# The mixture's scaled residual added by TensorE in the scatter's banks and normed from there tile by tile; the last layer's projection begun on its first tile

## The diff under test

The zeros that open the four banks are replaced by a product of ALPHA times the identity (a new constant) with X, so that the banks hold ALPHA times X plus the mixture at the end. DVE's four additions go away. PE signals after every second bank of the last scatter, and `norm_affine` takes its statistics and its first step from the banks, one tile after the other. In the last layer each tile is transposed and modulated by itself (`turn_tile`, `modulate_tile`), and the first two pieces of the projection go through `first_pieces`, which does three groups of the first tile before it turns the second, with 128 columns in each matmul. ACT modulates all of tile 0 and half of tile 1, DVE the other half of tile 1 and then the gate's diagonal. PE's product for the gate's rows moves behind the first pieces. The path taken when an expert has too many positions (`dense`) writes its sums to the banks as well.

```diff
...
@@ -128,6 +128,7 @@
     fr = np.linspace(1e-4, 15, 16)[None, :]
     put("zt", np.concatenate([tl, np.cos(fr * w), -np.sin(fr * w)], -1).T)
     put("tri", q < k)
+    put("alpha", ALPHA * np.eye(P))
     put("iota", np.tile(np.arange(CAP), (P, 1)))
     put("low4", np.tile(np.tril(np.ones((4, 4)), -1).reshape(1, 16), (P, 1)))
     invf = np.zeros((P, 1))
...
@@ -972,7 +972,7 @@
                 pe.wait_ge(zeros_ready, L - 1)
                 for n in range(4):
                     pe.wait_ge(evicted[n], group_uses[n])
-                    mm(banks[:, n, :], SW[:, 0:P], YS, True, False)
+                    mm(banks[:, n, :], C("alpha"), X[:, n // 2, n % 2 * 512:n % 2 * 512 + 512], True, False)
                 g = ("pos", L)
                 bank = take(pe, g)
                 pe.wait_ge(select_ready, L - 1)
@@ -1046,7 +1046,8 @@
                             x = mm(banks[:, n, :], SW[half, t * P:t * P + P], YS[half, :], False, last)
                             if last and n == 0:
                                 x.then_inc(mixture_read, 1)
-                        return x
+                            if last and n % 2:
+                                x.then_inc(m["g_sum"], 1)
 
 
                     wait_evicted(pe, ("x0", L))
@@ -1081,7 +1082,7 @@
                                            w[h][:, j, hf * 512:hf * 512 + 512], h + j == 0, h * 4 + j == 7)
                         done(x, "down")
                     evicted_until("down", evictions("down", NE - 1))
-                    scatter(True).then_inc(m["g_sum"], 1)
+                    scatter(True)
 
                 def dense():
                     for n in range(4):
@@ -1316,21 +1317,23 @@
                     release(("wo", 2, hf), ("wo", 2, hf, 1))
 
             def hyena_block():
-                turn(("h", 3), X, x_ready, 2 * 5)
+                turn_tile(("h", 3), X, 0, x_ready, 11)
+                while group_n[0] % BANKS != 4:
+                    group_n[0] += 1
+                first_pieces(("h", 3), "hin", 0, X, x_ready, 12)
                 gate_rows(3, 0)
-                turn_evicted(("h", 3))
-                for j in range(6):
+                for j in range(2, 6):
                     w = wview(("hin", 0, j))
                     for q in range(2):
-                        pair_feature(("hin", j, q), w, q * N, UT)
-                    release(("hin", 0, j), ("hin", j, 1))
+                        pair_feature(("hin", 0, j, q), w, q * N, UT)
+                    release(("hin", 0, j), ("hin", 0, j, 1))
                 hyc = piece(pe, ("hyc", 0, 1))
                 cf, sf, ci, si = (hyc[:, 512 * i:512 * i + 512].rearrange("p (t n) -> p t n", n=N) for i in range(4))
                 for o in range(2):
                     if o == 0:
                         for j in range(2):
                             for q in range(2):
-                                wait_evicted(pe, ("hin", j, q))
+                                wait_evicted(pe, ("hin", 0, j, q))
                     for cg in range(2):
                         if o == 1:
                             pe.wait_ge(z_ready, 4 * cg + 4)
@@ -1685,8 +1688,11 @@
                 mixture_input(2)
 
             def hyena_block():
+                norm_std(0)
                 wait_evicted(act, ("ada", 3, 9, "x"))
-                modulate(("h", 3), UT, 3, 0)
+                modulate_tile(("h", 3), 3, 0, 0, (0, 1))
+                norm_std(1)
+                modulate_tile(("h", 3), 3, 0, 1, (0,))
                 gate_rows(3, 0)
                 for o in range(2):
                     for cg in range(2):
@@ -1702,7 +1708,6 @@
                 block_one(l)
             attention_block()
             mixture(2)
-            norm_std(0, 1)
             hyena_block()
             mixture(3)
             norm_std(0, 1)
@@ -1822,14 +1827,14 @@
 
             norms = [0]
 
-            def half_stats(t, h):
-
-                return V.bn_stats(bn[:, t, h, :], X[:, t, h * 512:h * 512 + 512])
-
-            def stats(t, halves=(0, 1)):
+            def half_stats(t, h, src=None):
+
+                return V.bn_stats(bn[:, t, h, :], X[:, t, h * 512:h * 512 + 512] if src is None else src[h])
+
+            def stats(t, halves=(0, 1), src=None):
 
                 for h in halves:
-                    x = half_stats(t, h)
+                    x = half_stats(t, h, src)
                 link(x)
                 norms[0] += 1
                 V.bn_aggr(mv[:, t, :], bn[:, t, :, :].rearrange("p a b -> p (a b)")).then_inc(var_ready, 1)
@@ -1845,13 +1850,20 @@
                 V.tensor_scalar(dst[:, t, :], X[:, t, :], mv[:, t, 0:1], rstd[:, t:t + 1], ALU.subtract, ALU.mult)\
                     .then_inc(xn_ready, 1)
 
-            def norm_affine(t, k, halves=(0, 1)):
-
-                stats(t, halves)
+            def norm_affine(t, k, halves=(0, 1), src=None):
+
+                stats(t, halves, src)
                 dve.wait_ge(lnrow_loaded, 32 * (k + 1))
                 x = X[:, t, :]
-                link(V.scalar_tensor_tensor(out=x, in0=x, scalar=mv[:, t, 0:1], in1=lnrow[:, 0, :],
-                                            op0=ALU.subtract, op1=ALU.mult))
+                if src is None:
+                    link(V.scalar_tensor_tensor(out=x, in0=x, scalar=mv[:, t, 0:1], in1=lnrow[:, 0, :],
+                                                op0=ALU.subtract, op1=ALU.mult))
+                else:
+                    for h in range(2):
+                        half = slice(h * 512, h * 512 + 512)
+                        y = V.scalar_tensor_tensor(out=x[:, half], in0=src[h], scalar=mv[:, t, 0:1],
+                                                   in1=lnrow[:, 0, half], op0=ALU.subtract, op1=ALU.mult)
+                    link(y)
                 inverse_std(t)
                 V.scalar_tensor_tensor(out=x, in0=x, scalar=rstd[:, t:t + 1], in1=lnrow[:, 1, :],
                                        op0=ALU.mult, op1=ALU.add).then_inc(x_ready, 1)
@@ -2204,12 +2216,6 @@
                         dve.wait_ge(m["scaled"], e + 1)
                         done(V.tensor_tensor(XE, XE, sh, ALU.add), "turned")
                         done(V.tensor_tensor(YS, start("down", e), gsplit, ALU.mult), "down")
-                    dve.wait_ge(m["g_sum"], 1)
-                    for n in range(4):
-                        xs = X[:, n // 2, n % 2 * 512:n % 2 * 512 + 512]
-                        x = V.scalar_tensor_tensor(out=xs, in0=xs, scalar=ALPHA, in1=banks[:, n, :],
-                                                   op0=ALU.mult, op1=ALU.add)
-                    x.then_inc(mixture_done, 1)
 
                 def dense():
                     V.memset(ACC, 0.0).then_inc(m["pw"], 1)
@@ -2234,10 +2240,14 @@
                     for t in range(TT):
                         V.tensor_tensor(ACC[:, t, :], ACC[:, t, :], grow[:, :], ALU.mult).then_inc(m["pw"], 1)
                     dve.wait_ge(m["pw"], 3)
-                    for t in range(TT):
-                        x = V.scalar_tensor_tensor(out=X[:, t, :], in0=X[:, t, :], scalar=ALPHA, in1=ACC[:, t, :],
+                    for n in range(4):
+                        t, half = n // 2, slice(n % 2 * 512, n % 2 * 512 + 512)
+                        x = V.scalar_tensor_tensor(out=banks[:, n, :], in0=X[:, t, half], scalar=ALPHA, in1=ACC[:, t, half],
                                                    op0=ALU.mult, op1=ALU.add)
-                        x.then_inc((mixture_read, mixture_done)[t], 1)
+                        if n == 0:
+                            x.then_inc(mixture_read, 1)
+                        if n % 2:
+                            x.then_inc(m["g_sum"], 1)
 
                 wait_evicted(dve, ("rows", L, 1, 1))
                 fits = dve.value_load(flag[0:1, 0:1], min_val=0, max_val=1)
@@ -2245,9 +2255,9 @@
                     grouped()
                 with dve.Else():
                     dense()
-                dve.wait_ge(mixture_done, L - 1)
                 for t in range(TT):
-                    norm_affine(t, 2 * L + 1)
+                    dve.wait_ge(m["g_sum"], t + 1)
+                    norm_affine(t, 2 * L + 1, src=[banks[:, 2 * t + h, :] for h in range(2)])
 
             def clamp(b):
 
@@ -2400,13 +2410,13 @@
                 modulate_tile(("m", 2), 2, 24, 1, 1)
 
             def hyena_block():
+                modulate_tile(("h", 3), 3, 0, 1, 1)
                 gate_diag(3, 0)
-                modulate(("h", 3), UT, 3, 0)
                 cw = S("hyconvw")
                 for j in range(6):
                     for q in range(2):
 
-                        g = ("hin", j, q)
+                        g = ("hin", 0, j, q)
                         bank = filled(dve, g)
                         two = [(4 * j + 2 * q + c, bank[:, c * N:c * N + N]) for c in range(2)]
                         for ch, ps in two:
```

(3 more changed lines are left out.)

## The computation

```python
ALPHA = (2 * DEPTH) ** 0.25          # DEPTH = 2
def layer_norm_2(x, g, b):
    mu = xf.mean(-1, keepdims=True)
    var = jnp.square(xf - mu).mean(-1, keepdims=True)
    y = (xf - mu) * lax.rsqrt(var + LN_EPS) * g + b
# end of a layer with a mixture:   x = layer_norm_2(ALPHA * x + gate * mixture(u), g, b)
# start of the last layer:         u = x * (1 + scale) + shift;  proj = u @ hy_w_in   (1024 x 3072)
```

## Where the time went without the edit

| | |
|---|---|
| median of three runs | 2518.83 us (2517.06 to 2518.84) |
| profiled execution | 2518.36 us, span 2516.3 us |
| PE busy | 2358.8 us (94%) |
| DVE busy | 925.1 us (37%) |
| ACT busy | 353.5 us (14%) |
| DMA, mean over the span | 279 GB/s |
| chain that ended last | PE 74%, DMA 19%, DVE 3%, ACT 2% |

### Its profile

One profiled execution on the slowest core, in us unless ns is written; L12 is line 12 of the kernel. 1 busy time (PEld: TensorE's weight loads), 2 busy tenths in 40 slices (PEclk: granted clock), 3 DMA queues, 4 the chain that ended last, 5 costly groups with the idle time before them and its releaser, 6 DMA issues.

```text
span 2516.3 us, 26389 instructions
## 1 busy us (share of the span) xinstructions
PE 2358.8 (94%) x10608; PEld 1407.4 (56%) x10608; DVE 925.1 (37%) x1976; ACT 353.5 (14%) x717; POOL 31.5 (1%) x54
## 2 busy tenths in 40 slices
PE   6999999999899999999998999988889989988986
PEld 5878698458678697457654333333377543333332
DVE  5244544544544455122754111111145531111113
ACT  1211111001120110011342111111100021111111
POOL 0100000001000000000000000000000000000000
PEclk9999999999899999999998999999989989999999
DMA  8644878756247688632035999999874359999996
GB/s 306 251 162 166 318 252 281 289 178 227 84 173 288 225 301 286 232 134 84 1 144 225 409 428 428 428 428 429 364 257 176 116 227 429 429 428 429 429 429 272
DMA packets 160899, 700.91 MB, mean 279 GB/s; under 512 B 6064, under 2 KB 15536, under 8 KB 135216
## 3 DMA queue, kind: packets, MB, share of 16 engines
q1 hardware_dynamic: 158512, 691.36, 69.9%
q0 software_dynamic: 2304, 8.39, 0.9%
HBM read 694.48 MB, written 5.24 MB: 278 GB/s over the span
## 4 chain that ended last, share of the span: by engine, by line
PE 74%; DMA 19%; DVE 3%; ACT 2%; issue 1%; SPq 1%; DVEq 0%; ACTq 0%
PE banks L614 72%; DMA ring<-in_exp_w_down_dram 19%; DMA ring<-in_w_ada_dram 1%; ACT UT L1408 1%; PE banks L751 0%; DVE acc L1751 0%; PE banks L683 0%; ACT arena L1615 0%; SPq L2574 0%; DVE X L1856 0%; DVE arena L2206 0%; DVE arena L2199 0%; PE banks L1157 0%; SPq L2648 0%; PE banks L998 0%
## 5 line engine op out<-in xcount | busy, mean ns | idle before, releaser
L614 PE MATMUL banks<-ring,arena 128*64 128x512 f32 (+2 forms) x3776 | 976.2, 593 | 77.6 <-DVE arena L2206 29.2
L614 PE MATMUL banks<-UT,ring 128*128 128x256 f32 (+1 forms) x3568 | 726.4, 362 | 6.0 <-ACT UT L1408 3.0
L614 PEld LDWEIGHTS banks<-ring,arena 128*64 128x64 f32 (+1 forms) x3776 | 360.6, 147 | 657.3 <-issue 617.3
L614 PEld LDWEIGHTS banks<-UT,ring 128*128 128x128 f32 x3568 | 617.4, 192 | 89.8 <-issue 15.4
L1778 DVE SCALAR_TENSOR_TENSOR acc<-ring,cact,acc 128x512 f32<-128x512 f32 x280 | 212.7, 760 | 9.9
L2198 DVE TENSOR_TENSOR arena<-arena,banks 128x512 f32<-128x512 f32 x32 | 34.0, 1063 | 441.1 <-PE banks L614 441.1
L1588 ACT ACTIVATE arena<-banks 128x512 f32<-128x512 f32 (+1 forms) x96 | 65.2, 679 | 798.4 <-PE banks L614 759.3
L614 PE MATMUL banks<-arena 64*128 64x512 f32 (+5 forms) x768 | 151.1, 442 | 5.0 <-ACT arena L1455 2.8
L614 PEld LDWEIGHTS banks<-arena 64*128 64x128 f32 (+2 forms) x768 | 73.5, 175 | 83.7 <-issue 68.8
L2206 DVE TENSOR_TENSOR arena<-banks,acc 128x512 f32<-128x512 f32 x32 | 22.1, 692 | 208.6 <-PE banks L614 208.6
L614 PE MATMUL banks<-ring,XN 128*128 128x512 f32 (+1 forms) x192 | 72.9, 539 | 0.0
(11 more groups left out here) (242 smaller groups left out, 1378.7 us busy)
## 6 DMA issues: line engine op xcount, KB each, us to landing
ring<-in_exp_w_gate_dram SPq DMA_DIRECT2D x64, 2048.0 KB, 22.1
ring<-in_exp_w_up_dram SPq DMA_DIRECT2D x64, 2048.0 KB, 25.2
ring<-in_exp_w_down_dram SPq DMA_DIRECT2D x64, 2048.0 KB, 17.1
ring<-in_w_in_dram SPq DMA_DIRECT2D x26, 2048.0 KB, 14.1
ring<-in_mod_w_dram SPq DMA_DIRECT2D x24, 2048.0 KB, 8.1
ring<-in_w_ada_dram SPq DMA_DIRECT2D x20, 2048.0 KB, 8.5
ring<-in_w_up_dram SPq DMA_DIRECT2D x16, 2048.0 KB, 8.2
ring<-in_w_down_dram SPq DMA_DIRECT2D x16, 2048.0 KB, 7.9
```

What stands on the lines that cost most here:

```text
L614: return nc.tensor.matmul(o, lhs, rhs, start=start, stop=stop)
```

## Timing with the edit

The edit hardly moved the run time (-0.22%).

The median fell from 2518.2 us to 2512.75 us (15 runs each, 2516.53 to 2519.15 and 2510.65 to 2513.91). The ratio is 0.9978, with a 95% interval of 0.9970 to 0.9986: 5.45 us or 0.22% faster. The profiled execution took 2513.17 us, span 2511.1 us.

A forecast was written before the change was run, and what follows sets the result against it. The prediction took DVE to set the pace while PE stands still at the end of each mixture. Gains of 3.1 and 3.7 us, about 6.8 us, gave 2512.0 us, with 2508.8 to 2514.8 us as the range.

The forecast's parts named there:

- the step that missed: Last layer's start: after ACT's modulations overlap half with the transposes, tile 0's matmuls run in earnest from about 1834 us.
- two terms: Gains of 3.1 us at the kernel's end and 3.7 us from the last layer's start, about 6.8 us together.
- The end of the kernel: After the last scatter: additions (2.5 us) go, tile 0's norm starts 1 us sooner, half reads cost 0.2 us per tile; 3.1 us earlier.
- Tile 0 sooner: Ahead of the last layer: without DVE's 2.5 us of additions, X's first tile is ready at about 1829.9 instead of 1833.2 us.
- its 29 us of records: Projection's first two pieces: 256 records of 0.113 us, 29 us, against 128 of 0.22 us, 28 us, before.
- The low clock: Last layer's start: if the first 25 records or so run at the low clock, first pieces and gate's rows end near 1867 us.
- The value of the start on tile 0: First pieces and gate's rows end near 1867 instead of 1871 us: 4 us, or 2 us if the clock rises only at 1843.
- The shift passes to the end: Behind the last layer's start: a chain of PE work, expert weights released by PE's first reads, so the gain should reach the end.

## Review

### Why the prediction was nearly right, and the step that missed

The forecast was 2512.0 us (a gain of 6.8 us, in a range of 2508.8 to 2514.8 us), and 2512.75 us (a gain of 5.45 us) was measured. That the time is closer than the gain is luck: the forecast counts from 2518.83 us, the median of three runs, and fifteen runs of the same kernel gave 2518.2 us. One of its two terms held and the other was too large by 1.2 us.

**The main cause of the gain** is that X is normed sooner at the end of each of the two mixtures, because DVE no longer adds the residual and norms tile 0 while PE still scatters into tile 1's banks. With that alone, and the last layer's start left as it was, the kernel took 2510.86 us, a ratio of 0.9970 (0.9959 to 0.9981) to the kernel before, against 0.9978 (0.9970 to 0.9986) for the whole change. (A first version, with banks numbered so that PE waited 1.60 us for DVE behind the projection, took 2512.29 us, 0.9978.) With the last layer's start on tile 0 alone, and the norm left as it was, the ratio was 0.9997 (0.9988 to 1.0006).

**The end of the kernel** was forecast to come 3.1 us sooner. From the last scatter's start to the end it took 13.30 us instead of 16.38: 3.08 us. The additions had taken 2.52 us up to the start of the statistics, DVE starts 0.82 us sooner against the scatter, and the norm of a tile takes 4.53 us from the banks instead of 4.40 us from X, 0.26 us for two tiles where 0.4 us were estimated. The statistics cost no more from PSUM: two took 1.30 us from the banks and 1.29 us from X. The 0.13 us for each tile are in the first step, two instructions of 512 elements from the banks (1.41 us) in place of one of 1024 from X (1.28 us); whether the split or the source makes them was not tried apart. The Trainium skill's page "VectorE: DVE Perf Modes", section "The perf-mode tier table", has `tensor_tensor` in f32 in the same mode, 1×, from SBUF and from PSUM; the trace agrees, as a TENSOR_TENSOR of 512 elements ahead of the last scatter of the first mixture took 0.69 us with an operand in the banks and 0.69 us without.

**Tile 0 sooner.** X's tile 0 was forecast about 3.3 us sooner at the last layer's start. It was ready 5.74 us after the start of the first mixture's last scatter, from which the times below are counted, instead of 8.96: 3.22 us. That step held.

**PE's start: the step that missed.** The matmuls on tile 0 were to run in earnest from 9.8 us after the scatter's start, when ACT had modulated the tile. They began at 10.49 us: ACT had the first half ready at 8.5 us, and by the profile PE then waited for the first piece of weights. Its load is issued when the first product of the last scatter is done, 1.15 us after the scatter's start, and landed 9.25 us later. The sum had no term for that landing. Before the change the load landed at about the same point, but PE came to it only 18.7 us after the scatter's start. The change brings PE's need for it ahead and does not move the load, so that what had come in time now came last. With the first two pieces loaded ahead of the scatter, PE began at 9.24 us, the granted clock was 1.00 again from 12.6 us after the scatter's start instead of 17.0 us (in steps of 2 us), and the projection ended 2.25 us sooner. The whole kernel then took 2508.42 us, 9.4 us below the kernel before that ran beside it, where the whole change is 5.45 us below; what goes beyond the projection's 2.25 us lies, by the profiles, ahead of the first scatter and in the clock of the last mixture, and is not shown to come from the loads.

The late start is 0.7 us of what was missing behind the first pieces. The first pieces and the gate's rows were to end 42.8 us after the scatter's start and ended at 44.2 us. The other 0.7 us are in the sum itself: its 29 us of records and 2.8 us more for 25 of them at the low clock, with the 1.7 us that the gate's rows took, are 33.5 us from PE's start, where it left 33 us, and the transposes of tile 1, 0.87 us, had no term. From PE's start to the end of the gate's rows 33.7 us were measured.

**The low clock** was sized well, if by an assumption for which the forecast names no row. PE stood still from 1826.95 to 1830.72 us; the granted clock was still 1.00 from 1828 to 1830 us, 0.58 in the next 2 us (most of them at 1.2 GHz), 0.50 from 1832 to 1840 us, and 1.00, that is 2.4 GHz, from 1842 us. The first 96 records took 13.40 us where 96 at 0.113 us are 10.8 us, so that some 23 ran at half speed; 25 were assumed. The Trainium skill's page "TensorE: Matmul & The Clock Gate", section "What's actually happening", puts it as "the default state is throttled, and activity releases the throttle"; the stretch agrees: 0.50 behind the idle time, 1.00 some time after PE was busy again.

**The value of the start on tile 0.** The forecast took 4 us from it and the earlier norm together up to the end of the first pieces and the gate's rows, or 2 us if the clock rose late. They ended 44.2 us after the scatter's start instead of 46.9: 2.7 us, and 2.50 us at the projection's end. The norm alone gave 3.3 to 3.4 us there. The start on tile 0 therefore took back 0.8 to 0.9 us at that point, for a reason that the two timelines show. With the norm alone PE resumed for good 10.3 us after the scatter's start, with the transposes of tile 1 and the gate's rows, which run during the low clock; with the whole change it resumed at 10.5 us, since the weights were not there sooner. Nothing was left to win, and the first two pieces in halves of 128 columns cost 256 records of 0.113 us, 28.9 us, against 27.6 us in four groups of 6.91 us. With the weights loaded sooner the start on tile 0 does pay: the projection then ends 97.35 us after the scatter's start, against 98.70 us with the norm alone.

**The shift passes to the end**, as forecast: 2.50 us at the projection's end were 3.27 us at the last mixture's first product and 2.84 us at its last scatter. The differences of 0.8 us and 0.4 us between these points are, but for one wait, not shown to be the change's. The wait is one of 0.38 us of PE for DVE in the router, which the new numbering of the banks removes. Otherwise the stretch from the projection's end to the experts took 113.2 to 114.6 us in all kernels but the one with the wait of 1.60 us, and the experts 458.0 to 460.8 us; the first expert's products alone took 17.59 us in two kernels, where the clock stayed up, 19.28 or 19.29 us in three and 20.37 us in one, where it fell. The products that open the last mixture's banks show no cost of the residual: 5.30 to 6.46 us with ALPHA times X in four kernels, 5.81 and 6.70 us with zeros in two.

**Left open:** with the norm alone the median was 1.9 us below that of the whole change, but the two ratios overlap. In the profiled runs 2.1 us of a difference of 2.6 us lie ahead of the first scatter, in work that both kernels share, and of the 0.9 us at the projection's end 0.2 us are left at the last mixture's first product. So the start on tile 0 brought nothing here; that it cost the whole kernel time is not shown.

### What to carry to other kernels

When a change lets an engine resume sooner, list everything that it waits for there, with the time at which each arrives, and not only the wait that ends last now: here the load of the weights, issued at a fixed event and landing 9.25 us later, became the last one as soon as the norm was 3.2 us faster and PE began on tile 0. Splitting work to begin on its first half pays only as far as the other inputs of that half are there; try each part of a double change alone, since 3.3 us and 1.7 us at the same point made 2.5 us together. And when a slot in a ring is free before the event that releases it, release it by its own last reader: that gave 2.25 us in the stage.

### What the runs showed of the hardware that was not expected

The first of six queued loads of 2 MB took 9.2 us to land, though from 1830 us on the DMA engines moved 385 to 408 GB/s, at which 2.1 MB would take 5.4 us; in the 2 us up to 1828 us they had moved 55 GB/s. By the rates of these steps they moved some 2.9 MB from the load's issue to its landing, an estimate. The loads were issued one behind the other into the same queue; whether the later ones delayed the first was not tried. Issued ahead of the scatter the quickest of the six landed 7.8 us after its issue.

TensorE's clock is worth about as much as a change of this size: the same 80 records at the start of the last mixture took 17.59, 19.28 or 20.37 us in kernels with the same work there. The granted clock stayed at 1.00 through the first and was at 0.50 or little above it for some us of the others, so that by these profiles its fall is not tied to a fixed place in the program.
